# A gated convolution and attention trunk: the first loads packed into five transfers, one ACT table load placed elsewhere, one DVE operation moved, 258 columns in place of 256

### What is the reference?

```python
def reference(x, norm_pre, w_in, conv_w, sinks, w_proj_a, w_proj_b, w_out, norm_post):
    for i in range(DEPTH):                      # DEPTH 1, x is 1 x 2048 x 1024, float32
        h = rms_norm(x, norm_pre[i])
        proj = jnp.einsum('bsd,de->bse', h, w_in[i])
        xa, b_gate, c_gate, z_a, q, k, v, z_b, g_a, g_b = jnp.split(proj, SPLIT_POINTS, axis=-1)
        u_a = b_gate * causal_depthwise_conv(c_gate * xa, conv_w[i]) * jax.nn.silu(z_a)
        y_a = jnp.einsum('bsc,cd->bsd', u_a, w_proj_a[i])
        u_b = sliding_window_attention_with_sinks(q, k, v, sinks[i]) * jax.nn.silu(z_b)
        y_b = jnp.einsum('bsc,cd->bsd', u_b, w_proj_b[i])
        merged = jax.nn.sigmoid(g_a) * y_a + jax.nn.sigmoid(g_b) * y_b
        out = jnp.einsum('bsd,de->bse', merged, w_out[i])
        x = x + rms_norm(out, norm_post[i])
    return x
```

### What was edited?

x (turned), and the v and k weights, lay in separate tensors and came in five and four transfers (and piece 2 in two halves). Now the pre-norm gains, x and the weights of the same row tiles lie in one tensor for each of five transfers: row tile 0 with the gains, row tile 1, and then pairs of row tiles. Piece 2 comes whole. The gains leave the small constants; DVE negates the sinks after the split of x, and ACT waits for the small constants after it. ACT's first instruction is a copy of 128x3 elements that are set on chip. The halo rows land in another buffer, and so do the post-norm gains. The low half of the turned probabilities is written by DVE ahead of all but the first split of a weight piece in jobs with channel-major output. Jobs that read 256 token columns of x in channel-major form now read the 258 columns that the convolution's jobs read; the extra two are left in PSUM.

```diff
-HALVED = 3
-X_PARTS = [(0, 1), (1, 2)] + [(k, k + 2) for k in range(2, KT, 2)]
+KV_PIECES = 2
+KV = PIECE * KV_PIECES // KT
+HEAD_PARTS = [(0, 1), (1, 2), (2, 4), (4, 6), (6, 8)]
+HEAD_AT = [KT + begin * (TH + KV) for begin, _ in HEAD_PARTS] + [KT + KT * (TH + KV)]
+HEAD_AT[0] = 0
+PIECE_ENDS = [end * KV_PIECES % KT == 0 for _, end in HEAD_PARTS]
...
-    stage = sb("stage", [P, KT * TH + D])
-    xt = stage[:, 0:KT * TH].rearrange("p (k n) -> p k n", k=KT)
+    stage = sb("stage", [P, HEAD_AT[-1]])
+    gpre = stage[:, 0:KT]
+
+    def xt(k):
+        begin = HEAD_PARTS[HEAD_PART[k]][0]
+        at = KT + begin * (TH + KV) + (k - begin) * TH
+        return stage[:, at:at + TH]
+
+    def kv_raw(n):
+        begin, end = HEAD_PARTS[n]
+        at = KT + begin * KV + end * TH
+        return stage[:, at:at + (end - begin) * KV]
+
+    def kv_split(ring, n):
+        begin, end = HEAD_PARTS[n]
+        p = begin * KV_PIECES // KT
+        return ring[:, p, begin * KV - p * PIECE:end * KV - p * PIECE]
+
-    halo_rows = stage[0:HALO, KT * TH:]
+    halo_rows = gates[0:HALO, :, :].rearrange("p k n -> p (k n)")
-    gpost = sb("gpost", [P, D])
+    gpost = stage[:, HEAD_AT[-1] - D:]
...
+    def kv_signal(n, part_ready, piece_ready):
+
+        ends = sum(PIECE_ENDS[:n + 1])
+        return (piece_ready, ends) if PIECE_ENDS[n] else (part_ready, n + 1 - ends)
...
-        return bank[:, JOB_BANK[j] - 1:JOB_BANK[j] + 1, 0:n]
+        return bank[:, JOB_BANK[j] - 1:JOB_BANK[j] + 1, TC - n:TC]
...
-            for n, (begin, end) in enumerate(X_PARTS):
-                tiles = slice(begin % 2, begin % 2 + end - begin)
-                sp.dma_start(xt[:, begin:end, :], x_turned[begin // 2][:, tiles, :]).then_inc(x_loaded[n], 16)
-                if begin % 2 == 0:
-                    load_half(begin // 4, begin // 2 % 2)
-            for p in range(2, HALVED):
-                load_half(p, 0)
-                load_half(p, 1)
-            for p in range(HALVED, ROWS_BEFORE):
+            for n in range(len(HEAD_PARTS)):
+                sp.dma_start(stage[:, HEAD_AT[n]:HEAD_AT[n + 1]], head[n]).then_inc(head_loaded[n], 16)
+            for p in range(KV_PIECES, ROWS_BEFORE):
                 load(p)
...
+                if j == 0 and k == HEAD_PARTS[HEAD_PART[k]][0]:
+
+                    pe.wait_ge(*kv_signal(HEAD_PART[k], part_lo_ready, wlo_ready))
...
-                        channel_jobs(SIDE_BY_SIDE[j], slice(HALO, TH))
+                        channel_jobs(SIDE_BY_SIDE[j], slice(TH - TC, TH))
...
-                elif kind in ("xa", "c"):
+                elif kind in CHANNEL_MAJOR:
                     channel_job(j, slice(TH - TC, TH))
-                elif kind in CHANNEL_MAJOR:
-                    channel_job(j, slice(HALO, TH))
...
+            def kv_hi(n):
+
+                A.activation(kv_split(w_hi, n), kv_raw(n), ACT.Copy).then_inc(
+                    kv_signal(n, part_hi_ready, whi_ready)[0], 1)
...
-            act.wait_ge(consts_loaded, 16)
+            act.wait_ge(pool_set, 2)
+            A.activation(half_rstd[:, :], mhalf[:, :], ACT.Copy)
             for k in range(KT):
+                n = HEAD_PART[k]
 
-                act.wait_ge(x_loaded[max(n for n, (begin, _) in enumerate(X_PARTS) if begin <= k)], 16)
-                A.activation(h_hi[:, k, :], xt[:, k, :], ACT.Copy, scale=gpre[:, k:k + 1]).then_inc(hhi_ready, 1)
-                if k % 2 == 0:
-                    split_half_hi(k // 4, k // 2 % 2)
+                act.wait_ge(head_loaded[n], 16)
+                A.activation(h_hi[:, k, :], xt(k), ACT.Copy, scale=gpre[:, k:k + 1]).then_inc(hhi_ready, 1)
+                if k == HEAD_PARTS[n][0]:
+                    kv_hi(n)
             for p in HI_BESIDE[-1]:
                 split_hi(p)
 
             act.wait_ge(pool_set, 3)
+            act.wait_ge(consts_loaded, 16)
...
+                if j in TURNED_AT and kind in CHANNEL_MAJOR:
+                    probs_lo(TURNED_AT[j])
                 for p in LO_BESIDE[j][1:]:
                     split_lo(p)
-                if j in TURNED_AT:
+                if j in TURNED_AT and kind in TOKEN_MAJOR:
                     probs_lo(TURNED_AT[j])
```

More of the change, by code:

```diff
@@ L48 @@
 RAW, RING = 5, 8
-HALVED = 3
-X_PARTS = [(0, 1), (1, 2)] + [(k, k + 2) for k in range(2, KT, 2)]
+KV_PIECES = 2
[3 more added lines that the diff above has]
+HEAD_AT[0] = 0
+HEAD_PART = [n for n, (begin, end) in enumerate(HEAD_PARTS) for _ in range(begin, end)]
+PIECE_ENDS = [end * KV_PIECES % KT == 0 for _, end in HEAD_PARTS]
 ROWS_BEFORE = 5
@@ L164, in dram @@
         return nc.dram_tensor(name, shape, f32, kind=kind).ap()
-    x_turned = dram("x_turned", [KT // 2, P, 2, TH])
+    head = [dram(f"head{n}", [P, HEAD_AT[n + 1] - HEAD_AT[n]]) for n in range(len(HEAD_PARTS))]
     x_own = dram("x_own", [NT, P, D])
@@ L169, in build_program @@
     pieces = dram("pieces", [NPIECES, P, PIECE])
-    small = dram("small", [P, KT + CW * KT + PAIRS + 1])
+    small = dram("small", [P, CW * KT + PAIRS + 1])
     norm_post = dram("norm_post", [1, D])
@@ L211, in build_program @@
     tanh_wide = gates[:, :, :].rearrange("p k n -> p (k n)").rearrange("p (t n) -> p t n", t=NT)
+    halo_rows = gates[0:HALO, :, :].rearrange("p k n -> p (k n)")
     x_rows = sb("x_rows", [P, NT, D])
-    gpost = sb("gpost", [P, D])
[L214 to L218, removed]
+    gpost = stage[:, HEAD_AT[-1] - D:]
+    consts = sb("consts", [P, CW * KT + PAIRS + 1])
+    taps = consts[:, 0:CW * KT].rearrange("p (w k) -> p w k", w=CW)
+    sink = consts[:, CW * KT:CW * KT + PAIRS]
+    halo_mask = consts[:, CW * KT + PAIRS:]
     nsink = sb("nsink", [P, PAIRS])
@@ L234, in build_program @@
     raw_loaded = [sem(f"raw_loaded{n}") for n in range(RAW)]
-    half_loaded = [sem(f"half_loaded{n}") for n in range(2 * HALVED)]
-    half_hi_ready, half_lo_ready = sem("half_hi_ready"), sem("half_lo_ready")
-    x_loaded = [sem(f"x_loaded{n}") for n in range(len(X_PARTS))]
+    part_hi_ready, part_lo_ready = sem("part_hi_ready"), sem("part_lo_ready")
+    head_loaded = [sem(f"head_loaded{n}") for n in range(len(HEAD_PARTS))]
     rows_loaded = [sem(f"rows_loaded{n}") for n in range(len(BLOCKS))]
@@ L271, in f @@
         return ap.bitcast(f32)
-    halves = (slice(0, PIECE // 2), slice(PIECE // 2, PIECE))
+    def kv_signal(n, part_ready, piece_ready):
+        ends = sum(PIECE_ENDS[:n + 1])
+        return (piece_ready, ends) if PIECE_ENDS[n] else (part_ready, n + 1 - ends)
     def job_bank(j):
@@ L314, in _ @@
         def _(sp):
-            def load_half(p, h):
-                sp.dma_start(w_raw[:, p, halves[h]], pieces[p][:, halves[h]]).then_inc(half_loaded[2 * p + h], 16)
             def load(p):
@@ L339, in _ @@
                 if p == 2 * RING:
+                    sp.wait_ge(wlo_ready, KV_PIECES)
                     sp.dma_start(gpost[:, :], norm_post.to_broadcast([P, D])).then_inc(gpost_loaded, 16)
@@ L360, in channel_tile @@
                 p = first + k // per
-                if n == 0 and k % per == 0:
-                    pe.wait_ge(half_lo_ready if p < HALVED else wlo_ready, p + 1)
-                if n == 0 and p < HALVED and k % per == per // 2:
+                if n == 0 and p >= KV_PIECES and k % per == 0:
                     pe.wait_ge(wlo_ready, p + 1)
+                if j == 0 and k == HEAD_PARTS[HEAD_PART[k]][0]:
+                    pe.wait_ge(*kv_signal(HEAD_PART[k], part_lo_ready, wlo_ready))
                 if j == 0:
@@ L548, in _ @@
             A = nc.scalar
-            def split_half_hi(p, h):
-                act.wait_ge(half_loaded[2 * p + h], 16)
-                A.activation(w_hi[:, p, halves[h]], w_raw[:, p, halves[h]], ACT.Copy).then_inc((half_hi_ready, whi_ready)[h], 1)
+            def kv_hi(n):
+                A.activation(kv_split(w_hi, n), kv_raw(n), ACT.Copy).then_inc(
+                    kv_signal(n, part_hi_ready, whi_ready)[0], 1)
             def split_hi(p):
[L556 to L561, removed]
+                act.wait_ge(raw_loaded[p % RAW], 16 * (p // RAW + (p % RAW >= KV_PIECES)))
                 if p >= RING:
@@ L745, in _, with kv_lo @@
             V = nc.vector
[L747 to L751, removed]
+            def kv_lo(n):
+                dve.wait_ge(*kv_signal(n, part_hi_ready, whi_ready))
+                V.tensor_tensor(kv_split(w_lo, n), kv_raw(n), f(kv_split(w_hi, n)), ALU.subtract).then_inc(
+                    kv_signal(n, part_lo_ready, wlo_ready)[0], 1)
             def split_lo(p):
[L754 to L757, removed]
                 dve.wait_ge(whi_ready, p + 1)
@@ L779, in maxima @@
                 else:
+                    dve.wait_ge(nsink_ready, 1)
                     dve.wait_ge(top_ready, s + 1)
@@ L936, in third_part @@
                 V.tensor_tensor(conv[:, pair, :], conv[:, pair, :], gates[:, 2:4, :], ALU.mult).then_inc(gated_ready, 1)
+            for k in range(KT):
+                dve.wait_ge(hhi_ready, k + 1)
```

(14 more changed lines are left out.)

### What does the profiler show before the change?

The page is one execution under the profiler, slowest core; times in us unless marked ns, Lnnn a source line. Parts: engine busy times, 40 slices in busy tenths (PEclk is TensorE's granted clock), DMA queues, the critical chain, the costliest instruction groups (busy, mean ns, idle before and its releaser), DMA issues.

```text
span 291.7 us, 5483 instructions; the slowest of 8 cores (287.8 to 291.7 us)
## 1 busy us (share of the span) xinstructions
PE 277.4 (95%) x1866; PEld 257.0 (88%) x1866; DVE 194.6 (67%) x274; ACT 166.0 (57%) x296; POOL 3.1 (1%) x12
## 2 busy tenths in 40 slices
PE   6588999999999899999999999999999999999992
PEld 5488999999999899999999988888888888888891
DVE  1563988869967856878778566594883664479142
ACT  3567967367466518748555779659753615526020
POOL 1001000000000000000000000000000000000000
PEclk9999999999999999999999999999999999999998
DMA  6999759836626633744844252655673557523011
GB/s 137 267 326 328 219 207 266 306 117 212 221 75 223 207 112 84 242 146 147 271 162 146 92 188 84 215 166 161 252 234 128 182 184 253 176 88 130 0 73 72
DMA packets 15370, 51.74 MB, mean 177 GB/s; under 512 B 1840, under 2 KB 2096, under 8 KB 15344
## 3 DMA queue, kind: packets, MB, share of 16 engines
q1 hardware_dynamic: 15200, 51.39, 55.2%
q10 hardware_dynamic: 144, 0.02, 0.0%
HBM read 50.35 MB, written 1.05 MB: 176 GB/s over the span
## 4 chain that ended last, share of the span: by engine, by line
PE 87%; DMA 5%; SPq 4%; issue 1%; ACT 1%; DVE 1%; POOL 0%; DVEq 0%; POOLq 0%; ACTq 0%
PE bank L353 83%; DMA stage<-x_halo 5%; SPq L316 2%; PE bank L419 1%; PE bank L431 1%; SPq L326 1%; PE bank L456 1%; SPq L322 1%; ACT stage L616 0%; SPq L335 0%; ACT w_hi L564 0%; POOL x_rstd L1043 0%; PE bank L464 0%; DVE x_rows L1025 0%; DVE pt_lo L796 0%
## 5 line engine op out<-in xcount | busy, mean ns | idle before, releaser
L760 DVE TENSOR_TENSOR w_lo<-w_raw,w_hi 128x1024 fp32r<-128x1024 f32 x87 | 104.4, 1220 | 31.3 <-ACT w_hi L564 31.1
L353 PE MATMUL bank<-h_hi,w_hi 128*128 128x256 f32 (+2 forms) x400 | 114.4, 286 | 4.6 <-DVE w_lo L750 4.6
L353 PE MATMUL bank<-h_hi,w_lo 128*128 128x256 f32 (+2 forms) x400 | 113.4, 284 | 0.0
L353 PE MATMUL bank<-h_lo,w_hi 128*128 128x256 f32 (+2 forms) x400 | 113.4, 284 | 0.0
L564 ACT ACTIVATE w_hi<-w_raw 128x1024 fp32r<-128x1024 f32 x87 | 87.4, 1049 | 13.6 <-PE bank L353 8.8
L353 PEld LDWEIGHTS bank<-h_hi,w_hi 128*128 128x128 f32 x400 | 76.2, 190 | 5.9 <-issue 5.9
L353 PEld LDWEIGHTS bank<-h_lo,w_hi 128*128 128x128 f32 x400 | 76.2, 191 | 0.0
L353 PEld LDWEIGHTS bank<-h_hi,w_lo 128*128 128x128 f32 x400 | 76.2, 190 | 0.0
L353 PE MATMUL bank<-w_hi,ua_hi 128*128 128x512 f32 (+1 forms) x72 | 26.6, 370 | 0.0
L353 PE MATMUL bank<-w_hi,ua_lo 128*128 128x512 f32 (+1 forms) x72 | 26.4, 366 | 0.0
L353 PE MATMUL bank<-w_lo,ua_hi 128*128 128x512 f32 (+1 forms) x72 | 26.4, 366 | 0.0
(11 more groups left out here) (102 smaller groups left out, 288.7 us busy)
## 6 DMA issues: line engine op xcount, KB each, us to landing
w_raw<-pieces SPq DMA_DIRECT2D x87, 512.0 KB, 4.2
w_raw<-pieces SPq DMA_DIRECT2D x6, 256.0 KB, 8.9
x_rows<-x_own SPq DMA_DIRECT2D x2, 512.0 KB, 12.8
out<-x_rows SPq DMA_DIRECT2D x4, 256.0 KB, 2.1
stage<-x_turned SPq DMA_DIRECT2D x3, 320.0 KB, 8.7
gpost<-norm_post SPq DMA_DIRECT2D x1, 512.0 KB, 6.5
stage<-x_turned SPq DMA_DIRECT2D x2, 160.0 KB, 4.2
stage<-x_halo SPq DMA_DIRECT2D x1, 256.0 KB, 14.0
```

What stands on the lines that cost most here:

```text
L353: mm = nc.tensor.matmul(dst, s, v, start=first and n == 0, stop=last and n == 2)
L760: V.tensor_tensor(w_lo[:, p % RING, :], w_raw[:, p % RAW, :], f(w_hi[:, p % RING, :]), ALU.subtract).then_inc(wlo_ready, 1)
```

### What were the times without the change?

| | |
|---|---|
| median of 3 runs | 293.58 us (292.6 to 293.59) |
| the profiled execution | 293.12 us, span of its slowest core 291.7 us |
| spans of the eight cores | 287.8 to 291.7 us |
| PE busy | 277.4 us (95%) |
| DVE busy | 194.6 us (67%) |
| ACT busy | 166.0 us (57%) |
| 16 DMA engines, mean busy share of the first five slices (7.3 us each), tenths | 6 9 9 9 7 |
| GB/s in these slices | 137 267 326 328 219 |
| granted TensorE clock, mean of the slowest core | 0.997 |

### What happened to the run time?

The kernel now needs 1.1% less time.

| | before | after |
|---|---|---|
| median | 293.58 us (4 runs, 292.6 to 293.99) | 290.04 us (4 runs, 288.98 to 291.28) |
| ratio, with 95% interval | | 0.9891 [0.9848, 0.9933] |
| once more, on another chip | 293.53 us | 289.62 us, 0.9873 [0.9847, 0.99] |
| profiled execution, span of its slowest core | 293.12 us, 291.7 us | 291.28 us, 289.5 us |
| spans of the eight cores | 287.8 to 291.7 us | 285.8 to 289.5 us |

The medians differ by 3.5 us, and by 3.9 us in the second comparison; the ratios say 1.1% faster (interval 0.7 to 1.5%) and 1.3% (interval 1.0 to 1.5%). Now and then an execution is disturbed, with one die at a lower granted clock and a longer time; the ratios leave these out and are not the quotient of the two medians, so the two can differ by some tenths of a us. Busy times hardly move: what went away is mostly idle time of TensorE.

The account below looks back on a forecast made before the run. TensorE was taken to bound the kernel from the first q job on, waiting for loads only before it and at the norm spread. Gains of 1.5, 0.5 and 0.5 us summed to 2.5 us: 291.1 us, range 289.0 to 293.2.

Parts of the forecast that it names:

- The opening statement: Before the first q job and at the token-norm spread, TensorE waits for loads; most of the change can pay at the kernel's start.
- The low half, 0.5 us: At the turned probabilities, moving the low half's write removes part of TensorE's 1.2 us wait: 0.5 us gain.
- The head, 1.5 us: Up to the norm spread: v and k jobs end 3 us earlier, but halo rows landing 1.5 us earlier limit the gain.
- TensorE waiting there longer than before: At the norm spread, TensorE waits longer for the halo rows, although they land 1.5 us earlier.
- The table load: Before the first product, ACT's load ended at 5.61 us; first product expected at 7.4 us, not 7.76.
- The 258 columns, 0.5 us: In 768 matmuls, the wider shape takes no longer, 282 against 285 ns in mean: 0.5 us gain.
- The other side: Halo rows land 2 us later, columns cost 0.6 us, low half wins nothing: 296.2 us; slower by over 0.5%, chance 0.05.

### Why was the prediction right in its time, and which of its terms were not?

**Main cause of the measured outcome.** The kernel took 290.04 us in place of 293.58 (ratio 0.9891 [0.9848, 0.9933]). The largest part is the low half of the turned probabilities, which DVE now writes before a weight split and not after it: alone this edit took 1.6 us off (293.84 to 292.21 us, 0.9945 [0.9924, 0.9966]), and a stop of TensorE of 1.2 us, which ended at 99.59 us, went to 0. The packed head (the five transfers, the early table load and the moved buffers) alone took 1.0 us off (to 292.84 us, 0.9963 [0.9949, 0.9978]), the 258 columns alone nothing that can be told from zero (293.51 us, 0.9995 [0.9974, 1.0016]). The product of the three is 0.9903. From the start of the norm spread to the end the time fell by 2.3 us in the median of the cores, from 263.0 to 260.7.

**The prediction** was 291.1 us, a gain of 2.5 us, with a range of 289.0 to 293.2 us and a chance of 0.70 for faster by over 0.5%. The direction held, and the time lies in the range, which was wide enough for gains from 0.4 to 4.6 us. The opening statement, that most of the gain would come from the head, did not hold: the head was worth 1.0 of 3.5 us and not 1.5 of 2.5. That the sum is off by 1 us only is in part luck, as the head's term was too large and the low half's too small.

- *The low half, 0.5 us: the term that was mis-sized.* The row showed that TensorE waited 1.2 us for it, once, and I took "part of" that as 0.5. It was worth 1.6 us: the whole stop went away (from the end of the transposes to the next scores 8.56 us became 7.19), and another of 0.2 us, which stood in no row of waits (144 matmuls took 17.49 us and then 17.28). The timeline would have settled the first: the high half was ready at 96.24 us, DVE came to the low half at 98.43, and in between it did a split that nobody needed that early and waited 0.47 us for ACT. Where an engine with slack has the wanted operation behind another one in its order, the whole wait can go.
- *The head, 1.5 us.* Measured 1.0 us when made alone (1.1 by the ratio, interval 0.6 to 1.5). I had the last x and weights landing at about 12 us, the v and k jobs ending near 16, and the halo rows, which the norm spread needs, landing 1.5 us earlier, as a cap. The data came about as expected: on the slowest core the last part of x was split from 12.7 us on. The end of the v and k jobs did not: the first q job started at 17.3 us in the mean of the cores, against 17.5 before, and on the slowest core at 17.6 against 19.2. The halo rows were issued 3.6 us earlier in the mean (7.1 against 10.7 us), not 2, and landed 0.7 us earlier (23.3 against 24.1), not 1.5. Nor were they alone the cap: on the slowest core before, ACT was done with the second block of rows at 26.03 us, and the halo rows landed at 26.1; on the slowest core after, the second block came last. The gain of the head comes from the cores that were late: before, four of eight issued the halo rows at about 12 us and started the spread at 27.4 to 28.8 us, the others issued at about 9.3 and started at 24.8 to 26.4; after, all issued by 7.8 us, and only one core started the spread after 26.8.
- *"TensorE waiting there longer than before".* On the slowest core it did, 1.56 us in place of 0.82. On most cores it did not: before, seven of eight waited there for the token norm (0.2 to 0.9 us), after, three (0.6 to 1.6), and none in the second trace of the changed kernel. TensorE reached the spread late, since the first q job hardly started earlier.
- *What I had left out: the clock.* In the changed kernel TensorE starts its first product earlier and then stands idle for the next row tiles, whose data keep their own pace (2.18 us on the slowest core). On four of its eight cores the granted clock then fell to half, 1.2 GHz, and they started the first q job at 17.85 us in the mean, the other four at 16.74. At half clock the matmuls of 320 columns start every 0.27 us and not every 0.147. The Trainium skill, "TensorE: Matmul & The Clock Gate", Part 1, says that the clock gate has these two levels and falls back to the lower one when TensorE is not busy enough; the trace agrees in the two levels. With ten more warm-up matmuls and a first product 2.5 us later, the clock held on all cores and the first q job started 0.4 us earlier, but the time stayed the same (289.76 against 289.62 us). It is not shown that the packed head loses the clock more often: in the kernel before, two cores stood at half clock for part of 9 to 18 us, but with the loads in their old order and only the low half moved, or only the columns changed, four and five of eight cores fell too. So the clock is part of why the v and k jobs ended late, before and after; it is not where much time could be won.
- *The table load.* Its 1.28 us lay ahead of the first product, and moved alone it made that start 0.8 us earlier and the kernel no faster (1.0002 [0.9985, 1.002]). The Trainium skill, "ScalarE: Activation LUTs", "What ACT_TABLE_LOAD costs", gives about 1283 ns for such a load, and the rows agree with 1.28 us. The prediction counted only 0.4 us of it, in the first product's start, which came 1.5 us earlier on the slowest core, and nothing in the sum.
- *The 258 columns, 0.5 us.* The sign was right, from rows that gave the wider shape 282 ns against 285. Alone they shortened the time from the spread to the end by 0.3 us, which in the kernel's time cannot be told from zero; with the low half moved as well they are worth about 0.4 us. Over all matmuls of either width at full clock, starts lie 119.9 ns apart at 256 columns and 119.3 to 119.5 at 258.
- *The other side* (halo rows later, columns dearer, 296.2 us) had nothing in it: in the mean the halo rows landed earlier, and the columns cost nothing.

What stays open: which part of the head made its 1.0 us, the five transfers, the whole second weight piece or the moved buffers, as only the table load was tried by itself; why the issue of the loads took longer on half of the cores before; and the difference between the parts' product and the whole (0.9903 against 0.9891 and 0.9873), to which the columns' gain with the low half moved contributes, but which lies within the intervals of the parts.

### What carries over to other kernels?

A short wait of the bounding engine on an engine with much slack is worth a look at that engine's order: if the wanted operation stands behind one that is needed later, moving it can take away the whole wait, and here it was worth more than the rebuilt load sequence. An earlier first operation was worth nothing here (0.8 us earlier, ratio 1.0002), as the data after it kept their pace; ask when the last operand of the stage is there and what the stage hands to next. And in a kernel timed by its slowest core, compare the cores: a gain that only the late ones have counts in full, and a single profile of the slowest core does not show it.

### What did the runs show of the hardware that was not expected?

- 258 columns went slightly faster than 256: over all such matmuls of the eight cores at full clock, starts lie 119.5 ns apart against 119.9 in the kernel before, and 119.3 in the changed kernel. With 256 columns nearly all distances are 119 to 121 ns, with 258 they scatter from 115 to 124. Why is not known. The Trainium skill, "TensorE: Matmul & The Clock Gate", Part 1, gives the distance of two starts at full clock as the columns divided by 2.4 GHz plus about 2.5 ns, 109.2 ns for 256; the trace, where each matmul has a weight load of its own, has 10.7 ns more, and the measurement decides.
- The length of an idle stretch did not tell whether the clock would fall: in the kernel before, core 3 stood idle for 2.32 us and kept 2.4 GHz, core 4 stood idle for 2.35 us and fell to half; in the changed kernel one core stood idle for 3.14 us and kept it, and another fell after stretches of 0.65 and 0.98 us. After the fall it stayed down for 3.4 to 6.8 us in all these traces, with TensorE busy for most of that time.
- The packed head alone moved the slow cores and not the fast one: over its runs the fastest core's span is 289.1 us in both kernels, the slowest 291.0 against 292.4. With it 2 of 96 cores had a mean granted clock below 0.9855, before 41 of 272; whether that is the cause was not tested.
